# Products of a zeroed tile in TensorE's first waits of a differential attention layer

## What was changed

A tile of 128 x 512 bfloat16 is zeroed by GpSimd. TensorE waits for that, and multiplies the tile by its own first 128 columns into the bank `tr`: 30 times before the first projection, 6 times between the first half of tile 0 and that of tile 1, and 12 times before it turns tile 0's rotated queries and keys. Nobody reads these products; the later writers of `tr` start anew.

```diff
@@ layer_a_heads @@
+        idle = sb("a_idle", [P, 512], BF16)
...
+        idle_zeroed = sem("a_idle_zeroed")
...
+            def keep_busy(times):
+
+                for _ in range(times):
+                    pe.matmul(tr[:], idle[:, 0:P], idle[:], start=True, stop=True)
+
             def turn_qk(m):
...
             def step(c, proj, mid, late, tail):
                 first = 3
                 if c == 0:
+                    pe.wait_ge(idle_zeroed, 1)
+                    keep_busy(30)
                     project(0, range(0, 4))
+                    keep_busy(6)
                     project(1, range(0, 4))
                     first = 4
                 elif c == 1:
...
                     project(c, range(0, first))
+                if c == 1:
+                    keep_busy(12)
                 if mid:
                     turn_qk(c - 1)
...
+            pool.memset(idle[:], 0.0).then_inc(idle_zeroed, 1)
             pool.wait_ge(ga_loaded, 32)
             token_factor(0)
             run_steps(step)
```

## What the kernel has to compute

```python
D_MODEL = 1024; SEQ = 1024; CHUNK = 64; A_HEADS = 8; A_HEAD_DIM = 64
...
h = _rmsnorm(x, norm_a[l])
q, k, v, g = jnp.split(h @ w_in_a[l], [A_QK, 2 * A_QK, 2 * A_QK + A_WIDTH], axis=-1)
q = _rope(q.reshape(b, s, 2 * A_HEADS, A_HEAD_DIM), pos)
k = _rope(k.reshape(b, s, 2 * A_HEADS, A_HEAD_DIM), pos)
...
s = jnp.einsum('bqhd,bkhd->bhqk', q, k, preferred_element_type=jnp.float32) * (A_HEAD_DIM ** -0.5)
p = _masked_softmax(s, q_pos, k_pos).reshape(b, A_HEADS, 2, sq, -1)
a = p[:, :, 0] - lam * p[:, :, 1]
return jnp.einsum('bhqk,bkhe->bqhe', a.astype(v.dtype), v)
...
o = _rmsnorm(o, subln_a[l]) * (1.0 - lam_init)
o = o.reshape(b, s, A_WIDTH) * jax.nn.silu(g)
x = x + o @ w_out_a[l]
```

## Where the time went without the edit

| | before |
|---|---|
| median of the timed runs, us | 849.32 |
| the profiled execution's own time, us | 851.57 |
| its span on the slowest core (core 7), us | 849.4 |
| spans of cores 0 to 3, us | 679.2, 715.6, 832.2, 810.8 |
| spans of cores 4 to 7, us | 849.0, 847.9, 845.2, 849.4 |
| mean granted TensorE clock of core 7 | 0.960 |
| TensorE busy, core 7 | 767.5 us, 90% |
| VectorE, ScalarE, GpSimd busy | 60%, 54%, 30% |

### Profiler output for the unedited kernel

How to read it: one execution, slowest core, us unless ns; L and a number is a source line. 1 busy time by engine, 2 the same in 40 slices (tenths; PEclk the granted TensorE clock), 3 DMA queues, 4 the chain that set the end, 5 groups by cost and what they waited for, 6 DMA issues and landing times. The chain is left out here.

```text
span 849.4 us, 12644 instructions; the slowest of 8 cores (679.2 to 849.4 us)
## 1 busy us (share of the span) xinstructions
PE 767.5 (90%) x4004; PEld 628.8 (74%) x4004; DVE 513.3 (60%) x1249; ACT 455.0 (54%) x1299; POOL 255.9 (30%) x530
## 2 busy tenths in 40 slices
PE   4699999999999999999999999984999996786875
PEld 3578888888888888888888888864788876664662
DVE  3588767767757767767776776762443433357413
ACT  4677656656666656665765565652332322347332
POOL 0254434434444434444434434431000001210000
PEclk9899999999999999999999999997899998799788
DMA  7751111111111111111111111102534216346300
GB/s 218 232 170 45 41 35 45 38 48 37 49 32 47 37 35 45 50 36 47 32 41 44 47 38 31 48 29 86 153 106 115 60 47 193 112 126 197 113 19 21
DMA packets 55495, 62.57 MB, mean 74 GB/s; under 512 B 7104, under 2 KB 39872, under 8 KB 55424
## 3 DMA queue, kind: packets, MB, share of 16 engines
q1 hardware_dynamic: 55424, 61.71, 24.7%
HBM read 55.63 MB, written 6.06 MB: 73 GB/s over the span
## 5 line engine op out<-in xcount | busy, mean ns | idle before, releaser
L111 PE MATMUL core_a_pj<-core_wide_h,core_a_xTh 128*128 128x512 f32 x512 | 215.3, 421 | 12.0 <-DVE core_wide_l L548 10.6
L112 PE MATMUL core_a_pj<-core_wide_l,core_a_xTh 128*128 128x512 f32 x512 | 203.8, 398 | 0.0
L113 PE MATMUL core_a_pj<-core_wide_h,core_a_xTl 128*128 128x512 f32 x512 | 203.7, 398 | 0.0
L483 ACT ACTIVATE core_a_p<-core_a_sc,core_a_nmax 128x256 f32<-128x256 f32 (+7 forms) x128 | 94.8, 742 | 73.2 <-DVE core_a_nmax L597 69.8
L111 PEld LDWEIGHTS core_a_pj<-core_wide_h,core_a_xTh 128*128 128x128 f32 x512 | 97.6, 191 | 30.5 <-issue 10.6
L113 PEld LDWEIGHTS core_a_pj<-core_wide_h,core_a_xTl 128*128 128x128 f32 x512 | 97.1, 190 | 23.8
L112 PEld LDWEIGHTS core_a_pj<-core_wide_l,core_a_xTh 128*128 128x128 f32 x512 | 97.9, 191 | 17.7
L698 POOL TENSOR_TENSOR core_a_roped<-core_a_xcos,core_a_xsin 128x128 f32<-128x128 f32 x128 | 82.9, 667 | 74.0 <-DVE core_a_xsin L644 74.0
L469 ACT ACTIVATE core_a_aT<-core_a_tr 128x512 f32<-128x512 f32 (+2 forms) x96 | 47.2, 492 | 106.9 <-PE core_a_tr L375 106.9
L597 DVE TENSOR_REDUCE core_a_nmax<-core_a_sc 128x1 f32<-128x256 f32 (+7 forms) x128 | 97.0, 758 | 4.4
L390 PE MATMUL core_a_o<-core_a_v,core_a_aT 128*128 128x128 f32 x576 | 77.4, 280 | 0.5 <-ACT core_a_aT L469 0.4
(11 more groups left out here) (190 smaller groups left out, 1381.4 us busy)
## 6 DMA issues: line engine op xcount, KB each, us to landing
core_a_raw<-in_w_in_a SPq DMA_DIRECT2D x64, 256.0 KB, 2.8
core_p_raw<-in_w_b SPq DMA_DIRECT2D x24, 192.0 KB, 3.0
core_a_xraw<-in_xT SPq DMA_DIRECT2D x8, 512.0 KB, 4.5
core_oin<-in_x SPq DMA_DIRECT2D x8, 512.0 KB, 5.4
scratch_o<-core_a_og SPq DMA_DIRECT2D x64, 64.0 KB, 1.5
core_oin<-scratch_o SPq DMA_DIRECT2D x8, 512.0 KB, 5.4
core_oa_x<-in_x SPq DMA_DIRECT2D x8, 512.0 KB, 4.1
core_w_out_b<-in_w_out_b SPq DMA_DIRECT2D x2, 2048.0 KB, 19.3
```

The lines of the kernel that those rows point to most:

```text
L111: pe.matmul(out, stat[0], mov[0], start=first, stop=False)
L112: pe.matmul(out, stat[0], mov[1], start=False, stop=False)
L113: return pe.matmul(out, stat[1], mov[0], start=False, stop=last)
L483: act.activation(dst.rearrange("p (b n) -> p b n", b=len(ch)), sc[:, ch[0][0]:ch[0][0] + len(ch), 0:ch[0][2]], ACT.Exp, bias=nmax[:, mp:mp ...
```

## On the chip

The edit hardly moved the run time (+0.43%).

| | before | after |
|---|---|---|
| median of 21 runs each, us | 848.51 | 852.09 |
| ratio to before, 95% interval | | 1.0043, 1.003 to 1.0055 |
| the profiled execution's own time, us | 851.57 | 853.78 |
| its longest span, us (core) | 849.4 (7) | 850.3 (4) |
| time less longest span, that execution, us | 2.2 | 3.5 |

The change costs 0.43%, 3.6 us, a small loss, but clear of the noise, and 0.1 us past the upper end of the range.

A forecast was written before the change was run, and what follows sets the result against it. TensorE was held busy in nearly all of layer A's steady part, but waiting for others in the first 28 us, where the change acts. 849.3 us less 0 to 1.7, likely 0.3, gave 849.0 us, range 845.5 to 852.0.

The forecast's parts named there:

- The clock's gain is hidden: First projections: products take 0.39 us at high clock, 0.63 at low, but waits ended by VectorE, ScalarE and transfers hide this.
- A low stretch stays behind the first scores: Behind TensorE's wait for the first keys: seven products at 0.24 us more stay low, at most 1.7 us.
- Fillers fit into the idle: Before the first projection: 30 fillers take 12.9 us, at most 5 us past the first weights; the 5.2 us idle absorbs it.
- Fillers cost little: First three idles of TensorE: the added products of zeros add little, as the 5.2 us idle takes up their overrun.
- the sum: Whole kernel: 849.3 us less 0 to 1.7 us, likely 0.3.
- The strongest way to slower: Before first scores: longer idle brings a second low stretch, 1.7 us; fillers spill past rotation, about 1.5 us; 852.5 us.
- the change moves no transfer: First 28 us: no transfer and no ScalarE or VectorE work moves, and those end all four TensorE waits.

## Afterwards

### Why the prediction missed a small loss

The forecast was 849.0 us, 0.3 us less than before, and at most 852.0; the kernel went from 848.51 to 852.09 us, 0.43% slower. The main cause that the runs show is not in any core's span: the program with all 48 products spends 3.8 us of its time outside the longest span, where the kernel before spends 2.0 to 2.2 us. That is 1.7 us of the 3.6. The single runs do not even overlap: 1.6 to 2.8 us in every run with up to 36 products, 3.2 to 4.8 us in every run with 48. Without this 1.7 us the kernel would be at 850.4 us, inside the range, but still slower and not faster.

- **The clock's gain is hidden: right.** The prediction held that the first projections are followed by waits that VectorE, ScalarE and transfers end, so that a high clock gains nothing. On cores 4 to 7 together, 74 projection products took 0.60 us or more ahead of the first scores before the change, and 18 after it. Yet the first scores start 5.31 us behind ScalarE's square, which a transfer releases, on all four cores before and after, and within 0.02 us of that on 36 of 40 cores in ten profiles. On core 4 the projection before them took 1.7 us less, and the wait behind it took that up.
- **A low stretch stays behind the first scores: right, in sum.** From the first scores to 100 us the four cores ran 20 projection products at 0.60 us or more before the change and 26 after it (22 in a second profile of the changed kernel). It moved between cores: 6 to 8 on core 4, 0 to 12 on core 5, 8 to 6 on core 6, 6 to 0 on core 7, where the projection ahead of the scores ran low instead. So the granted clock of core 4, 0.83 and then 0.67 from 35 to 45 us, stands for one core and not for all.
- **Fillers fit into the idle: right, in TensorE's schedule.** The prediction allowed 12.9 us for the 30 and up to 5 us past the first weights, which a later wait takes up. They took 8.7 us on core 7 and 9.6 us on core 5, and ended at most about 1 us behind the first split weights (core 5). The first projection of core 7 began at 11.49 instead of 10.65 us, nearly all of it because VectorE began the first split 0.84 us later there. With 42 in front of it the first projection began at 13.0 to 14.0 us, and on each core a wait of 4.4 to 5.4 us for the rotated tile was left behind it.
- **"Fillers cost little", as the sum had it: the step that failed.** The sum went from spans to time with no term for what lies outside the spans, as if that were fixed. It is not: with 0, 12, 30 or 36 products it was 2.0 to 2.1 us, with 48 it was 3.8 to 3.9 us. It made no difference whether the last 12 stood before the rotation, in the first wait or at the end of layer A, so it goes with how many products the program holds and not with what TensorE does early. With the 12 at the layer's end no other cost shows: the longest span was 846.4 ± 0.5 us against 846.5 ± 0.3 before, and the mean time was 1.6 us higher, all of it outside the span.
- **The strongest way to slower was named wrongly, and its number came near by luck.** It had a second low stretch and fillers that spill past the rotation, 852.5 us, which the range of up to 852.0 did not even take in. The fillers ended before the rotated tile came; 2.6 to 3.7 us of wait were left on cores 4 to 7.

What is left of the 3.6 us, up to 1.9, would lie inside the spans, and is not settled. With the whole change the longest span was 848.9 ± 0.8 us beside 848.2 ± 1.0 before, and with 42 products in the first wait and 6 in the second 847.4 ± 0.5 beside 846.5 ± 0.3; both point to about 1 us, and neither is clear of its error. One candidate is the transfer that releases the square. The prediction said that the change moves no transfer, but the square started at 30.0 us on average over cores 4 to 7 before, at 31.2 and 30.9 in two profiles of the changed kernel and at 30.9 with 42 and 6, while it started at 29.4 to 30.2 us in the six other kernels. With one or two profiles of each kernel this is a hint and no proof. Later on the single profiles do not decide it either: the 169th projection product on record started at 78.8 us on average before and at 81.4 and 79.7 us in the two profiles of the change, but at 80.3 and 78.6 us in two kernels that both keep the 30 and the 6 and have no products before the rotation, and so are alike in these first 100 us.

What makes the time outside the spans step up is open too. The number of products in the program and the number that run are the same in every kernel here, no experiment put instructions on another engine, and the trace does not say whether the time goes before the first instruction, after the last, or into cores that start at different times.

The Trainium skill, page "Runtime: NRT & Kernel Launch", section "Instruction fetch mechanics", states that an engine's instructions are refilled in blocks of 16 KiB, 256 instructions. A jump between two sizes would be in keeping with a block more, but no run here shows that it is one. The page of the profile counts the packets of the instruction queues; the kernel with 30 and 6 products and the changed kernel have the same lines, in this order:

```profile
q8 instruction: 34, 0.56, 0.3%
q14 instruction: 42, 0.34, 0.1%
```

```profile
q8 instruction: 34, 0.56, 0.3%
q14 instruction: 42, 0.34, 0.1%
```

So the packets inside the span do not tell 2.0 from 3.8 us. They rise elsewhere: from 33 and 38 with 12 products to 34 and 42 with 30, where the time outside the span stays at 2.0 us.

### What to carry to other kernels

Raising the clock in a stretch pays only if TensorE ends that stretch: here two projections ran in front of waits that other engines and transfers end, and what the clock gave was waited away. Small changes should be judged by time less longest span as well as by the spans; that difference lay between 1.6 and 2.7 us in all runs of the kernel before whose spans are on record, and a jump of 1.7 us that no trace shows stands out in it. Filler instructions need not be free even where they run in idle time: here up to 36 products cost nothing outside the spans, and 48 cost 1.7 us.

### What was not expected of the hardware

The time outside the longest span had a step in the size of the program: 2.0 to 2.2 us on average up to 12718 recorded instructions on the slowest core, 3.8 to 3.9 us at 12741 or 12742, on both chips where the two sizes ran side by side, and with the last 12 products in three places. Between 36 and 48 products nothing was run, so where the step lies and whether more steps follow is open.
